# Layer norm in a two-layer transformer kernel: 1/sqrt as Exp of minus half Ln on ACT, in place of Sqrt on ACT and a reciprocal on DVE

### What does this kernel compute?

```python
def layer_norm(x, g, b):
    xf = x.astype(jnp.float32)
    mu = jnp.mean(xf, axis=-1, keepdims=True)
    var = jnp.mean(jnp.square(xf - mu), axis=-1, keepdims=True)
    return ((xf - mu) * lax.rsqrt(var + LN_EPS) * g + b).astype(x.dtype)

def post_norm(x, y, gate, g, b):
    return layer_norm(ALPHA * x + (1.0 + gate[:, None, :]) * y, g, b)
...
        y = swiglu(modulate(x, sh1, sc1), p['w_ffn1_up'][l], p['w_ffn1_down'][l])
        x = post_norm(x, FFN_RES * y, g1, p['ln_g'][l, 0], p['ln_b'][l, 0])
        h = modulate(x, sh2, sc2)
...
        x = post_norm(x, y, g2, p['ln_g'][l, 1], p['ln_b'][l, 1])
        y = swiglu(modulate(x, sh3, sc3), p['w_ffn2_up'][l], p['w_ffn2_down'][l])
        x = post_norm(x, FFN_RES * y, g3, p['ln_g'][l, 2], p['ln_b'][l, 2])
```

### What does the change do?

The root and the reciprocal of a tile, Sqrt on ACT and then RECIPROCAL on DVE, become two activations on ACT: Ln of the variance plus the epsilon, and Exp of minus half of that. The semaphore that releases the application of the norm on DVE is now incremented by ACT. Nothing else changes; the root in GLA's own norm (`g_rs4`, L1065) stays a Sqrt.

```diff
@@ -514,7 +514,9 @@
         e.activation(out=mu, in_=mu_ps, func=AF.Identity)
         e.activation(out=va, in_=mu_ps, func=AF.Square).then_inc(a_mu, 1)
         e.wait_ge(v_var, L + 1)
-        e.activation(out=rs, in_=va, func=AF.Sqrt, bias=EPSP, scale=1.0).then_inc(a_sd, 1)
+        e.activation(out=rs, in_=va, func=AF.Ln, bias=EPSP, scale=1.0).then_inc(a_sd, 1)
+        e.wait_ge(a_sd, L + 1)
+        e.activation(out=rs, in_=rs, func=AF.Exp, scale=-0.5).then_inc(a_rs, 1)
 
     def dve_ln_stats(e, li, lo, n):
         L = LNT[li, lo]
@@ -522,15 +524,13 @@
         mu_ps, e2_ps = stat_banks(li, lo, n)
         e.wait_ge(a_mu, L + 1)
         e.tensor_tensor(out=va, in0=e2_ps, in1=va, op=ALU.subtract).then_inc(v_var, 1)
-        e.wait_ge(a_sd, L + 1)
-        e.reciprocal(out=rs, in_=rs).then_inc(v_rs, 1)
 
     def dve_ln_x(e, li, lo, n, c):
         i = xn_no(li, lo, c)
         mu, va, rs, tb = ln_bufs(li, lo, n)
         t1 = tb[i % 2][:, 0:n]
         xs = x[:, c, lo:lo + n]
-        e.wait_ge(v_rs, LNT[li, lo] + 1)
+        e.wait_ge(a_rs, LNT[li, lo] + 1)
         if i >= 2:
             e.wait_ge(a_xn, i - 1)
         e.tensor_tensor(out=t1, in0=xs, in1=mu, op=ALU.subtract).then_inc(v_t1, 1)
```

More of the change, by code:

```diff
@@ L263, in build_program @@
     a_sd = sem("a_sd")
-    v_rs = sem("v_rs")
+    a_rs = sem("a_rs")
     v_t1 = sem("v_t1")
```

### What does the profiler show before the change?

One profiled execution on the slowest core, in us unless ns is written; L12 is line 12 of the kernel. 1 busy time (PEld: TensorE's weight loads), 2 busy tenths in 40 slices (PEclk: granted clock), 3 DMA queues, 4 the chain that ended last, 5 costly groups with the idle time before them and its releaser, 6 DMA issues.

```text
span 4435.2 us, 58495 instructions; the slowest of 8 cores (4400.1 to 4435.2 us)
## 1 busy us (share of the span) xinstructions
PE 3191.2 (72%) x20768; PEld 1609.9 (36%) x20768; DVE 1380.8 (31%) x2428; ACT 1426.8 (32%) x2406; POOL 408.0 (9%) x616
## 2 busy tenths in 40 slices
PE   0498995655554698994568989856756668798993
PEld 0243442322222243441223434422335655343441
DVE  0022314333333212214232132155433445622313
ACT  0113214344344322215223231332134555523212
POOL 0000000000000000000100000023432111000000
PEclk9999997787777799997789999989876778899997
DMA  9743334231322343336964434331245553153332
GB/s 196 128 83 54 63 68 75 38 57 19 57 38 57 72 74 60 67 61 119 182 163 96 71 58 76 58 77 39 67 84 109 112 113 65 19 85 54 62 62 96
DMA packets 187337, 347.89 MB, mean 78 GB/s; under 512 B 63872, under 2 KB 133760, under 8 KB 182960
## 3 DMA queue, kind: packets, MB, share of 16 engines
q0 software_dynamic: 98160, 241.92, 33.4%
q1 hardware_dynamic: 88896, 102.24, 7.6%
HBM read 534.90 MB, written 51.10 MB: 132 GB/s over the span
## 4 chain that ended last, share of the span: by engine, by line
PE 54%; DVE 12%; issue 10%; ACT 10%; DMA 7%; SPq 3%; POOL 2%; another core or an unknown queue 1%; DVEq 0%; ACTq 0%; POOLq 0%
PE psF L716 13%; PE psF L698 13%; PE psF L703 12%; DMA k_wada<-w_ada 3%; DVE f_t L538 2%; DMA wada<-w_ada 2%; POOL q_st L1320 2%; PE psF L912 2%; DVE f_t L536 2%; PE psF L1560 2%; ACT f_h L555 1%; ACT x L548 1%; DVE q_t L1425 1%; SPq L1467 1%
## 5 line engine op out<-in xcount | busy, mean ns | idle before, releaser
L698 PE MATMUL psF<-f_h,f_wup 128*128 128x512 bf16 (+1 forms) x3520 | 715.0, 343 | 101.1 <-ACT f_sa L765 41.0
L703 PE MATMUL psF<-f_h,f_wup 128*128 128x512 bf16 (+1 forms) x3520 | 704.3, 340 | 1.7 <-DVE f_g L808 0.7
L716 PE MATMUL psF<-f_g,f_wdn 128*128 128x512 bf16 (+1 forms) x3520 | 645.9, 337 | 8.5 <-DVE f_g L808 8.5
L808 DVE TENSOR_TENSOR f_g<-psF,f_sa 128x512 bf16<-128x512 f32 (+1 forms) x440 | 252.8, 587 | 982.0 <-PE psF L703 846.0
L765 ACT ACTIVATE f_sa<-psF 128x512 f32<-128x512 f32 (+1 forms) x440 | 224.3, 511 | 826.2 <-PE psF L698 826.1
L698 PEld LDWEIGHTS psF<-f_h,f_wup 128*128 128x128 bf16 x3520 | 302.7, 98 | 447.5 <-issue 124.7
L703 PEld LDWEIGHTS psF<-f_h,f_wup 128*128 128x128 bf16 x3520 | 302.7, 98 | 344.8 <-issue 18.5
L716 PEld LDWEIGHTS psF<-f_g,f_wdn 128*128 128x128 bf16 x3520 | 295.2, 97 | 345.5 <-issue 11.2
L490 DVE SCALAR_TENSOR_TENSOR x<-psF,mods,x 128x512 f32<-128x512 f32 x192 | 143.8, 749 | 698.1 <-PE psF L716 613.9
L506 ACT ACTIVATE f_z<-x 128x512 bf16<-128x512 f32 (+1 forms) x200 | 108.5, 542 | 580.4 <-DVE x L490 572.6
L1560 PE MATMUL psF<-t_qz,t_kt 128*128 128x32 bf16 (+2 forms) x1776 | 170.1, 243 | 100.1 <-DMA t_qz<-qscr 87.7
(11 more groups left out here) (206 smaller groups left out, 3593.5 us busy)
## 6 DMA issues: line engine op xcount, KB each, us to landing
f_wup<-w_up POOLq DMA_DIRECT2D x176, 512.0 KB, 5.2
f_wdn<-w_dn POOLq DMA_DIRECT2D x64, 704.0 KB, 7.2
wada<-w_ada POOLq DMA_DIRECT2D x8, 2304.0 KB, 25.7
k_wada<-w_ada POOLq DMA_DIRECT2D x24, 768.0 KB, 16.4
qscr<-q_st SPq DMA_DIRECT2D x96, 128.0 KB, 1.7
t_v<-vscr SPq DMA_DIRECT2D x16, 768.0 KB, 10.5
t_qz<-qscr SPq DMA_DIRECT2D x64, 192.0 KB, 4.9
g_w<-w_in_v POOLq DMA_DIRECT2D x5, 2048.0 KB, 15.8
```

The costliest lines, as they stand in the source:

```text
L698: m = e.matmul(pa, lhsT=wt[:, 0, k, :], rhs=f_h[:, k, lo - h0:lo - h0 + n], start=(k == 0), stop=(k == KC - 1))
L703: m = e.matmul(pu, lhsT=wt[:, 1, k, :], rhs=f_h[:, k, lo - h0:lo - h0 + n], start=(k == 0), stop=(k == KC - 1))
L716: m = e.matmul(Y, lhsT=f_wdn[w % 2][:, kk, :], rhs=f_g[:, kk, lo - h0:lo - h0 + n], start=(kk == 0), stop=(kk == NJ - 1))
L808: e.tensor_tensor(out=f_g[:, j, lo - h0:lo - h0 + n], in0=bank(2 + u % 2, n), in1=f_sa[u % 2][:, 0:n], op=ALU.mult).then_inc(v_g, 1)
```

### How fast was the old version?

| | before |
|---|---|
| time, median of 3 runs | 4429.75 us (4426.06 to 4708.81) |
| the profiled execution: time, span of its slowest core | 4436.75 us, 4435.2 us |
| PE busy | 3191.2 us (72%) |
| DVE busy | 1380.8 us (31%) |
| ACT busy | 1426.8 us (32%) |
| chain that ended last: PE, DVE, issue, ACT, DMA | 54%, 12%, 10%, 10%, 7% |
| mean granted TensorE clock, slowest core | 0.875 of full speed |

### What was predicted before the run?

At the norms PE stands still while a chain of small ACT and DVE steps sets the time. Savings of 16, 6, 11 and 9 us sum to 42, taken as 38: 4392 us, range 4375 to 4420 us.

### Did it help?

Faster: a run takes 0.77% less time than it did.

The kernel became faster by 0.8%: the median of five runs is 4392.07 us, and the ratio to the kernel before is 0.9923, with a 95% interval of 0.9902 to 0.9943.

The account below looks back on a forecast made before the run.

Parts of the forecast that it names:

- FFN ends: End of each FFN: two reciprocals in the chain, second tile's copy and square behind the first Exp; 4 us, four times, 16 us.
- Pauses between FFN halves: Between FFN halves: PE waits for the second subtraction, which moves up 1.5 us, four times, 6 us.
- Output projection: Attention's output projection: DVE no longer blocked, residual adds go on 3 us earlier, three times, 9 us.
- GLA: GLA tiles: each saves 2.7 us and pays a load, the next tile's L1006 load falls away; 2.7 us, four times, 11 us.
- The rival, Ln and Exp from different tables: At the norms: some 50 further loads cost 64 us against the 42, about 4452 us; no separate chance given.

### Why was the prediction right in total, and wrong in two of its terms?

**The main cause is the length of the reciprocal.** On DVE a 128x512 reciprocal takes 3.35 us, and the Exp on ACT that took its place 0.63 us. When a cheap DVE operation of 0.43 us, which leaves out 1/sd (sd is the root that Sqrt gives), was put in the reciprocal's place, with Sqrt, its loads and the wait between the engines kept, the kernel took 4376.61 and 4378.91 us in two runs, against a median of 4433.37 us for the kernel before on that chip. So fewer waits between engines or fewer table loads are not the main cause. They count in the output projection, where the cheap operation gave 13.0 us and the change 18.0 us.

**FFN ends: right.** The prediction was 4 us at each of four, since two reciprocals follow one another there and the second tile's statistics would queue behind the first Exp. Measured: 16.0 us in sum, 3.3 to 4.4 us each. The chain of the kernel before, on core 5, with reciprocals back to back (timeline):

```profile
4376.88 3.35 DVE L526 RECIPROCAL f_rs<-f_rs 128x512 f32<-128x512 f32 x1 [2.10 <-ACT f_rs L517]
...
4380.15 0.63 DVE L524 TENSOR_TENSOR f_va<-psF,f_va 128x512 f32<-128x512 f32 x1
4380.87 0.63 ACT L517 ACTIVATE f_rs<-f_va 128x512 f32<-128x512 f32 x1 [3.12 <-DVE f_va L524]
...
4381.60 3.35 DVE L526 RECIPROCAL f_rs<-f_rs 128x512 f32<-128x512 f32 x1 [0.82 <-ACT f_rs L517]
...
4385.56 0.69 DVE L536 TENSOR_TENSOR f_t<-x,f_mu 128x512 f32<-128x512 f32 x1
```

and after the change:

```profile
4326.61 0.63 ACT L519 ACTIVATE f_rs<-f_rs 128x512 f32<-128x512 f32 x1
4327.15 0.58 ACT L514 ACTIVATE f_mu<-psF 128x512 f32<-128x512 f32 x1
4327.63 0.59 ACT L515 ACTIVATE f_va<-psF 128x512 f32<-128x512 f32 x1
4328.32 0.69 DVE L526 TENSOR_TENSOR f_va<-psF,f_va 128x512 f32<-128x512 f32 x1 [3.80 <-ACT f_va L515]
...
4330.88 0.69 DVE L536 TENSOR_TENSOR f_t<-x,f_mu 128x512 f32<-128x512 f32 x1
```

From the start of the first reciprocal to the first row of the norm's application it was 8.68 us; from the start of the first Exp it is 4.27 us. The copy and square did queue behind the Exp (4327.15), as forecast.

**Pauses between FFN halves: right, a little high.** Forecast 1.5 us each, 6 in all. The second subtraction did come 1.5 us earlier in three FFNs and 1.8 us in the other; 4.9 us in all were left by the next half's first gate product.

**Output projection: the term was mis-sized, 9 us for 18.** The mechanism was as forecast (DVE no longer blocked, residual adds earlier). But DVE had been blocked for its own wait for Sqrt (0.82 us) as well as for the reciprocal (3.35 us): the adds start 4.17 us earlier in place of the 3 us assumed, and 5.46 us at the first tile boundary, where a table load went as well. And four boundaries gain, not three. PE's pauses there shrank by 15.3 us in all on one core (at the second boundary from 4.76 to 1.14 us), and its granted clock in the stage rose from 0.84 to 0.94 of full speed, which the forecast left out. With only this stage's norms changed, the stage was 18.2 us shorter and the kernel's ratio was 0.9954 (0.9919 to 0.9989).

**GLA: the gain was given back, 1 us for 11.** The forecast took 2.7 us for each of four tiles: 1.4 in the norm, and 1.28 for a table load that the next tile no longer pays. The norm did get shorter, by 1.1 to 1.5 us in each of these four, and the load did go. What failed is the step from the pause to the tile: the forecast took a shorter pause as a shorter tile and left out the clock behind it. The next tile began at half clock and, in most tiles, stayed there longer. In the last full tile TensorE's granted clock rose from 1.2 to 2.4 GHz 3.3 to 4.2 us behind the tile's first matmul before the change, and 11.3 to 12.3 us behind it after, on all eight cores, at the same instructions; the query and key projections ran on at half clock, and the subtraction in the tile's norm came 3.7 us later after the preceding norm. By tile, on the mean of the cores, the change was -4.2, +0.3, +1.2, +2.2 and -0.7 us; the first gained most, as its norm got shorter and its clock had risen late (9.2 to 12.4 us) on seven cores before and did so on two after. With the norms of GLA left as they were and all others changed, the kernel took as long as with the full change (ratios 0.9904 and 0.9923, intervals overlapping), and GLA's stage was 1.4 us shorter than before in place of 1.0. With 1.4 us of needless copies added to each GLA norm, the clock in that tile rose 3.0 to 3.9 us behind the first matmul again, and the tile took 158.0 us in place of 159.6. With the cheap operation in the reciprocal's place the pause was the shortest (22.3 us), the rise was early in most tiles, and GLA gave 14.3 us. In the kernel before, with Sqrt and the reciprocal, the rise was late on four cores in tile 1 (counted from 0). So a late rise is not bound to Ln and Exp, nor to a short pause; that the moment at which PE resumes decides it fits all these runs, but is not shown.

**The rival, Ln and Exp from different tables, did not occur:** of the 50 further loads it needed there was none, and table loads fell by two in all.

The sum came out right by luck: the errors at GLA and at the output projection, 10 us too much and 9 us too little, cancelled (42 us forecast as the sum, 42.0 us measured on the mean of the cores; 37.7 us between the medians, with 38 taken). The total alone would have hidden both.

### What carries over to other kernels?

A reciprocal of a wide tile is dear on DVE (6.5 ns per column here, against 1.35 ns for a subtraction), and where it stands in a chain between engines it costs its whole length; whatever queues on DVE behind it pays DVE's wait for the other engine as well (0.82 us here). Count what else an in-order engine holds up while it waits, and count the boundaries. Where a short pause of PE lies in front of matmuls, check the granted clock behind it before and after: a shorter pause can go with a higher clock, as in the output projection, or with a late rise that eats the saving, as in GLA.

### What did the runs show of the hardware that was not expected?

The moment at which TensorE's clock comes back after a pause moved by 7 to 8 us with the same matmuls behind it: 3.5 to 4.0 us on six cores and 11.2 to 11.6 us on two in one execution of one kernel, after the same pause of 25.2 us (tiles 1 to 3 of GLA, with GLA's norms left as they were). On the late cores the subtraction in the last full tile's norm came up to 3.4 us later than in the kernel before, measured from the end of the preceding norm. The Trainium skill ("TensorE: Matmul & The Clock Gate", section "Part 1: The HAM clock gate (the "warmup" mystery)") says that the moment of the rise is not tied to the kernel's start and depends on where the first matmul lands, which these rows do not contradict; it gives the variation as about 500 ns either way, and the rows here show far more. What makes a given core land early or late was not settled: with 1.4 us of delay in each GLA norm the rise was early on all eight cores in two tiles and on five of eight in another, and the kernel with the shortest pauses (22.3 us) had it on all eight in two tiles and on two of eight in the tile between.
